# Transposes moved from TensorE to DMAs: gated rows, cached keys and retention keys

### What is the reference?

```python
qa, ka, va, za, qb, kb, vb, zb, ga, gb = layer_inputs(x, norm_g, w_in, ...)      # one projection of rmsnorm(x)
oa = diff_attention(qa, ka (with the cache), va, lam, alibi)                      # 4 heads of 128, two softmaxes each
ob, r = retention(qb, kb, vb, state)                                              # 4 heads of 128, chunks
oa = (rmsnorm(oa, subln_g) * (1.0 - lam_init)).reshape(B, T, W_A) * jax.nn.silu(za)
ob = rmsnorm(ob).reshape(B, T, W_B) * jax.nn.silu(zb)
m = ga * (oa @ w_oa) + gb * (ob @ w_ob)
return x + m @ w_out
```

### Which lines change?

The steps `rt`, `ct`, `oa` and `rb` go from the plan and from all engines. SyncE issues transposing DMAs in their place: from the retention keys to `kbT`, from the cached keys to `kcT` (planned four groups of attention steps ahead instead of two), and from new buffers of gated rows (three for branch A, two for branch B) to `oaT` and `obT`. Branch A is turned unit by unit, one head of up to three blocks at a time, branch B block by block. The vector of the sub-norm, before applied in ScalarE's copy, is multiplied into both halves of the weight `Woa` on VectorE. The first halves of `Woa` and `Wob` move to the place of `Wq`, so they are loaded after the last use of the cache's buffers; `Wout` moves by one place.

```diff
-FLOAT_US = 2.0
+TURN_DMA_US = 1.5
+TURN_LANDS_US = 2.5
...
-            base += [("rv", b), ("rt", b), ("rz", b), ("rs", b), ("ru", b)]
+            base += [("rv", b), ("rz", b), ("rs", b), ("ru", b)]
...
-            for u2, j2 in groups[k + 2] if k + 2 < len(groups) else ():
+            for u2, j2 in groups[k + 4] if k + 4 < len(groups) else ():
                 if u2[0] == "s" and u2[1] < 8 and j2 == 0:
-                    for i in range(2):
-                        put(("ct", u2[1], i))
+                    step("turn_keys", u2[1])
...
-    Woa = [Wv[:, 0:4, :], Wrz[:, 0:4, :]]
-    Wob = [Wv[:, 4:8, :], Wrz[:, 4:8, :]]
-    Wout = [WA[:, i * 4096:(i + 1) * 4096].rearrange("p (k n) -> p k n", k=8) for i in range(2)]
+    Woa = [Wq[:, 0:4, :], Wrz[:, 0:4, :]]
+    Wob = [Wq[:, 4:8, :], Wrz[:, 4:8, :]]
+    Wout = [WA[:, (i + 1) * 4096:(i + 2) * 4096].rearrange("p (k n) -> p k n", k=8) for i in range(2)]
...
+    ar = Area(WA[:, 8192:12288])
+    rows_a = [ar.take(384) for _ in range(3)]
+    rows_b = [ar.take(512) for _ in range(2)]
...
# VectorE
         def gated_b(b):
             c0, nt = blk_info(b)
             e.wait_ge(*at("brs", b))
+            if b >= 3:
+                e.wait_ge(*at("obT", b - 2))
             for h in range(4):
                 gated = gate_s[1][0:nt, h * 128:(h + 1) * 128] if b == 0 else obT[:, h, c0:c0 + 128]
-                ins = e.scalar_tensor_tensor(out=gated, in0=och[h][0:nt, :], scalar=brs[0:nt, h:h + 1], in1=gated,
+                turned = rows_b[b % 2][:, h * 128:(h + 1) * 128] if b else gated
+                ins = e.scalar_tensor_tensor(out=turned, in0=och[h][0:nt, :], scalar=brs[0:nt, h:h + 1], in1=gated,
                                              op0=ALU.mult, op1=ALU.mult)
...
+        def norm_gain(i):
+            e.wait_ge(*at("w", "oab", 0, i))
+            e.tensor_scalar(out=Woa[i], in0=Woa[i], scalar1=gsub, scalar2=None, op0=ALU.mult
+                            ).then_inc(up("gsub_w", "gsub_w", i), 1)
...
# GpSimd
             if last and u[0] == "s" and u[1] < 7:
-                e.wait_ge(*at("ct", u[1], 1))
+                for i in range(2):
+                    e.wait_ge(*at("kcT", u[1], i))
                 e.wait_ge(*at("pv_mm", u, j))
                 load_cache(u[1] + 1)
...
# SyncE
+        def turn_keys(g):
+
+            e.wait_ge(*at("kc", g))
+            for i in range(2):
+                if g:
+                    e.wait_ge(*at("s_mm", ("s", g - 1), 2 * i + 1))
+                e.dma_start_transpose(out=kcT[i].rearrange("p b h k -> p (b h) k"),
+                                      in_=kc[:, 2 * i:2 * i + 2, :].rearrange("p b c -> p (b c)")
+                                      ).then_inc(up("kcT%d" % i, "kcT", g, i, by=16), 16)
+
+        def rk(b, bk):
+            nt = blk_info(b)[1]
+            e.wait_ge(*at("khat", b))
+            if b:
+                e.wait_ge(*at("rs_mm", b - 1))
+            e.dma_start_transpose(out=kbT.rearrange("p (h t) -> p h t", h=4)[:, :, 0:nt], in_=khat[0:nt, :]
+                                  ).then_inc(up("kbT", "kbT", b, by=16), 16)
+
+        def gated_a(u):
+            e.wait_ge(*at("gated_a", u))
...
+            e.dma_start_transpose(out=oaT[:, u[2], c0:c0 + 128 * n].rearrange("p (m t) -> p m t", m=n),
+                                  in_=rows_a[rows_slot[u]][:, 0:128 * n]
+                                  ).then_inc(up("oaT%d" % rows_slot[u], "oaT", u, by=16), 16)
+
+        def gated_b(b):
+            c0, nt = blk_info(b)
+            e.wait_ge(*at("gated_b", b))
+            e.dma_start_transpose(out=obT[:, :, c0:c0 + nt], in_=rows_b[b % 2] if b else gate_s[1][0:NS, :]
+                                  ).then_inc(up("obT%d" % (b % 2 if b else 2), "obT", b, by=16), 16)
```

More of the change, by code:

```diff
@@ L152, in __init__ @@
         self.nbank = {"p": 0, "f": 0, "c": 0}
-        self.postponed = []
-        self.behind_gate = []
     def add(self, *step):
@@ L265, in estimate @@
             return self.estimate_attention(kind, *args)
+        if kind == "turn_keys":
+            on("sp", 2 * TURN_DMA_US)
+            return
         if kind in ("squares", "sf"):
@@ L279, in estimate @@
         b, bk = args[0], args[-1]
-        wide = args[1] if kind in ("oa", "rb") else 1
-        product = on("pe", self.PE_US.get(kind, 0.38) * self.part((kind, *args)) * wide, *self.inputs((kind, *args[:-1])), at("bank", bk))
+        product = on("pe", self.PE_US.get(kind, 0.38) * self.part((kind, *args)), *self.inputs((kind, *args[:-1])), at("bank", bk))
         act = self.ACT_US.get(kind)
         if act:
-            product = on("act", act + 0.37 * (wide - 1), product)
+            product = on("act", act, product)
         if kind in ("za", "rz"):
@@ L287, in estimate @@
         elif kind in self.DVE_US:
-            product = on("dve", self.DVE_US[kind] + 0.27 * (wide - 1), product)
+            product = on("dve", self.DVE_US[kind], product)
         made["bank", bk] = product
         made[(kind, *args[:-1])] = product
-        if kind == "ru":
+        if kind == "rk":
+            made["turned_k", b] = on("sp", TURN_DMA_US, product) + TURN_LANDS_US
+        elif kind == "ru":
             made["state", b + 1] = on("pool", 0.65, product)
@@ L294, in estimate @@
             made["root_b", b] = on("pool", ROOT_US, on("dve", 1.0, product))
-    PE_US = {"za": 1.9, "rk": 1.9, "rv": 1.9, "rz": 1.9, "rq": 0.95, "ro": 0.75, "ct": 0.6}
-    ACT_US = {"za": 0.6, "rz": 0.6, "rv": 0.6, "rq": 0.4, "ro": 0.8, "oa": 0.68}
-    DVE_US = {"rk": 0.7, "rt": 0.42, "rs": 0.7, "ru": 0.9, "rb": 0.42, "ct": 0.69}
+    PE_US = {"za": 1.9, "rk": 1.9, "rv": 1.9, "rz": 1.9, "rq": 0.95, "ro": 0.75}
+    ACT_US = {"za": 0.6, "rz": 0.6, "rv": 0.6, "rq": 0.4, "ro": 0.8}
+    DVE_US = {"rk": 0.7, "rs": 0.7, "ru": 0.9}
     @staticmethod
@@ L306, in inputs @@
         kind, b = f[0], f[1]
-        keys = {"rt": [("rk", b)], "rs": [("rt", b), ("rq", (b + 1) // 2, 3)], "ru": [("rv", b), ("rk", b)],
-                "ro": [("rs", b), ("state", b)], "rb": [("gated_b", b + f[-1] - 1)],
-                "oa": [("gated_a", "sf" if b == 0 else ("p", (b + 1) // 3, 3))]}
+        keys = {"rs": [("turned_k", b), ("rq", (b + 1) // 2, 3)], "ru": [("rv", b), ("rk", b)],
+                "ro": [("rs", b), ("state", b)]}
         return [self.made.get(key, 0.0) for key in keys.get(kind, [])]
@@ L364, in middle @@
         whole_fill = sum(cost(f) for f in base) + 17 * self.PE_US["za"]
-        self.clock = {"pe": 0.0, "act": 0.0, "dve": 0.0, "pool": 0.0}
+        self.clock = {"pe": 0.0, "act": 0.0, "dve": 0.0, "pool": 0.0, "sp": 0.0}
         self.made = {}
@@ L368, in middle @@
         filled = stepped = 0.0
-        heads_left = {t: 4 for t in range(len(TILES))}
         def step(*s):
@@ L389, in put @@
                 self.add("load_gates0")
-            if f[0] not in ("oa", "rb", "ct"):
-                filled += cost(f)
+            filled += cost(f)
         def emit(item):
@@ L400, in emit @@
             elif kind == "gated_b":
[L401 to L404, removed]
-            else:
[L406 to L409, removed]
+                self.on("sp", TURN_DMA_US, self.made["gated_b", u])
+            else:
+                self.on("sp", TURN_DMA_US, self.made["gated_a", u])
         def ready(item):
@@ L433, in wait @@
             bk = 6 + self.nbank["f"] % 2
-            late = FLOAT_US if f[0] in ("oa", "rb") else 0.0
-            return max([self.made.get(("bank", bk), 0.0)] + [x + late for x in self.inputs(f)]) - self.clock["pe"]
+            return max([self.made.get(("bank", bk), 0.0)] + self.inputs(f)) - self.clock["pe"]
         def put_next(limit):
@@ L508, in middle @@
         first_gates = [(self.gate_order()[i], i) for i in range(2)]
-        first_of_b = OUT_TILES[self.PASSES[0][0][0]][0]
         while base or floats or later or gates:
[L511 to L514, removed]
             if not put_next(0.1):
@@ L523, in middle @@
                     else:
-                        self.behind_gate, floats = floats, []
+                        put(floats.pop(0))
                 elif not put_next(3.0):
@@ L555, in output @@
             for _ in range(8 * len(tiles)):
[L556 to L559, removed]
                 self.add("gate", *order[n], n % 2)
-                if n == 0:
-                    for f in self.behind_gate:
-                        self.add(*f, self.bank("f"))
                 n += 1
@@ L732, in _write_program @@
     vb = ar.take(512)
+    last_oc = ar.take(128, F32)
+    ar = Area(WA[:, 8192:12288])
+    rows_a = [ar.take(384) for _ in range(3)]
+    rows_b = [ar.take(512) for _ in range(2)]
     ptile = [ar2.take(768) for _ in range(3)]
@@ L740, in _write_program @@
     Rb = [ar2.take(512) for _ in range(2)]
-    oc = [ar2.take(384, F32), ar.take(128, F32)]
+    oc = [ar2.take(384, F32), last_oc]
     och = [oc[0][:, 0:128], oc[0][:, 128:256], oc[0][:, 256:384], oc[1]]
@@ L767, in unit_keys, with turned_rows @@
```

(85 more changed lines are left out.)

### Where does the old version spend its time?

One profiled execution on the slowest core, in us unless ns is written; L12 is line 12 of the kernel. 1 busy time (PEld: TensorE's weight loads), 2 busy tenths in 40 slices (PEclk: granted clock), 3 DMA queues, 4 the chain that ended last, 5 costly groups with the idle time before them and its releaser, 6 DMA issues.

```text
span 728.7 us, 16904 instructions; the slowest of 8 cores (726.2 to 728.7 us)
## 1 busy us (share of the span) xinstructions
PE 679.3 (93%) x5370; PEld 387.3 (53%) x5370; DVE 351.6 (48%) x978; ACT 375.7 (52%) x732; POOL 221.8 (30%) x585
## 2 busy tenths in 40 slices
PE   3989999899999998999999899999999999999997
PEld 1344555356565655656565565654444545666643
DVE  2585777334646364555745665563232224222243
ACT  3375765577667677666767776662422201333300
POOL 2064444604243241232412333254222201222210
PEclk9999999999999999999999999999999999999999
DMA  8946996695040440404130300039900069600033
GB/s 171 179 129 186 249 247 145 128 166 63 3 59 3 59 54 7 60 2 59 21 40 1 67 2 3 1 49 163 203 6 1 0 189 275 187 1 1 1 115 131
DMA packets 40776, 62.48 MB, mean 86 GB/s; under 512 B 19121, under 2 KB 21297, under 8 KB 39922
## 3 DMA queue, kind: packets, MB, share of 16 engines
q0 software_dynamic: 23136, 25.33, 24.8%
q1 hardware_dynamic: 17554, 36.08, 15.4%
HBM read 68.77 MB, written 17.83 MB: 119 GB/s over the span
## 4 chain that ended last, share of the span: by engine, by line
PE 79%; ACT 6%; DVE 6%; issue 5%; DMA 2%; POOL 1%; DVEq 0%; ACTq 0%; POOLq 0%
PE psall L800 14%; PE psall L828 12%; PE psall L1094 8%; PE psall L1062 8%; PE psall L1068 8%; PE psall L1083 8%; PE psall L931 7%; PE psall L891 5%; PE psall L970 3%; ACT TMP L1194 2%; DMA WB<-w_in 2%; PE psall L873 1%; PE psall L817 1%; ACT TMP L1214 1%; PE psall L956 1%
## 5 line engine op out<-in xcount | busy, mean ns | idle before, releaser
L1194 ACT ACTIVATE TMP<-psall,consts 128x768 bf16<-128x768 f32 (+2 forms) x204 | 160.0, 829 | 34.5 <-PE psall L873 19.1
L1586 DVE SCALAR_TENSOR_TENSOR TMP<-TMP,psall 128x512 f32<-128x512 f32 (+2 forms) x80 | 47.4, 595 | 114.5 <-PE psall L1083 55.8
L828 PE MATMUL psall<-WA,XNT 128*128 128x512 bf16 (+1 forms) x408 | 97.3, 393 | 3.8 <-DVE XNT L1329 3.7
L800 PE MATMUL psall<-WB,XNT 128*128 128x512 bf16 (+1 forms) x408 | 96.4, 379 | 4.0 <-DVE TMP L1426 1.6
L1792 POOL TENSOR_TENSOR KVQ<-TMP 128x512 bf16<-128x512 f32 (+2 forms) x40 | 43.1, 1078 | 148.1 <-DVE TMP L1586 148.1
L931 PE MATMUL psall<-KVQ,TMP 128*128 128x129 bf16 x1088 | 85.5, 222 | 2.9 <-DVE TMP L1535 1.6
L1263 ACT ACTIVATE TMP<-psall,consts 128x512 f32<-128x512 f32 (+2 forms) x40 | 24.5, 613 | 106.0 <-PE psall L1062 75.2
L931 PEld LDWEIGHTS psall<-KVQ,TMP 128*128 128x128 bf16 x1088 | 66.1, 98 | 23.6 <-issue 19.0
L828 PEld LDWEIGHTS psall<-WA,XNT 128*128 128x128 bf16 (+1 forms) x408 | 39.8, 101 | 50.9 <-issue 11.2
L891 PE MATMUL psall<-KVQ 64*128 64x384 bf16 (+2 forms) x408 | 54.0, 312 | 8.1 <-ACT TMP L1194 5.7
L800 PEld LDWEIGHTS psall<-WB,XNT 128*128 128x128 bf16 (+1 forms) x408 | 37.7, 98 | 42.3 <-issue 5.9
(11 more groups left out here) (167 smaller groups left out, 1094.3 us busy)
## 6 DMA issues: line engine op xcount, KB each, us to landing
OAB<-x_p SPq DMA_DIRECT2D x15, 512.0 KB, 8.1
y_p<-KVQ SPq DMA_DIRECT2D x24, 256.0 KB, 2.7
KVQ<-x_p SPq DMA_DIRECT2D x9, 512.0 KB, 6.6
k_p<-TMP SPq DMA_DIRECT2D x16, 256.0 KB, 3.0
v_p<-TMP SPq DMA_DIRECT2D x16, 256.0 KB, 4.6
WB<-w_in POOLq DMA_DIRECT2D x16, 256.0 KB, 7.3
WA<-ck POOLq DMA_DIRECT2D x8, 512.0 KB, 7.1
WA<-cv POOLq DMA_DIRECT2D x8, 512.0 KB, 10.0
```

What stands on the lines that cost most here:

```text
L800: ins = e.matmul(banks[bk][0:nt, :], lhsT=XNT[:, kc_, c0:c0 + nt], rhs=Wt[:, kc_, :], start=(kc_ == 0), stop=(kc_ == 7))
L828: ins = e.matmul(banks[bk][0:nt, :], lhsT=XNT[:, c, c0:c0 + nt], rhs=Wt[:, c, :], start=(c == 0), stop=(c == 7))
L1194: ins = e.activation(out=p[:, 0:768].rearrange("p (c n) -> p c n", c=2)[:, :, c0:nq], in_=two[:, :, c0:nq], func=AF.Exp, bias=btab[:, col: ...
L1586: e.scalar_tensor_tensor(out=u[i][:, 0:n], in0=th[i][:, 0:n], scalar=1.0, in1=banks[4 * half + 2 + m][:, 0:n], op0=ALU.add, op1=ALU.mult). ...
```

### How long did it take before?

| What | Value |
|---|---|
| median of 3 runs | 735.13 us (733.84 to 736.94) |
| span of the profiled execution | 728.7 us (cores 726.2 to 728.7) |
| TensorE (PE) busy | 679.3 us, 93% |
| ScalarE (ACT) busy | 375.7 us, 52% |
| VectorE (DVE) busy | 351.6 us, 48% |
| GpSimd (POOL) busy | 221.8 us, 30% |
| share of the last chain: PE, ACT, DVE, DMA | 79%, 6%, 6%, 2% |

### Faster or slower?

The kernel now needs 0.8% more time.

The changed kernel takes 741.08 us (median of 10 runs) against 735.07 us before: ratio 1.008, 95% interval 1.0056 to 1.0104. It is slower by 0.8%, where 721 us was forecast.

The account below looks back on a forecast made before the run. TensorE was taken to bound the kernel where the change acts. 735.1 us less 18.7 for transposes removed plus 5 for new waits gave 721 us, with 710 to 743 in 8 of 10 cases.

Parts of the forecast that it names:

- new waits: TensorE waiting for data turned by DMAs, over the whole kernel: 5 us in sum.
- the term for the end of the middle stage: Last retention block: a longer tail, partly behind two gate products, costing up to 3 us.
- the price of a DMA: No row showed a transposing DMA; nearest were SyncE's plain 256 KB stores, 3.0 us, and the 512 KB cache load, 7.1 us.
- The latency of a transpose: A transposing DMA of the 128 to 256 KB turned here was estimated to take 3 to 5 us.
- the interval between keys and scores: Middle stage: two products of 1.74 us and about as much attention, some 7 us, cover most retention-key transposes.
- The other side: Transposing DMAs of 9 us or more hold up SyncE: 17 waits of 2 us, as much in cached keys; near 755 us; slower 0.21.
- The saving: 332 transposes of 0.056 us leave TensorE, 18.7 us, nearly all in stages that TensorE bounds.

### Why was the prediction wrong?

The prediction said: 332 transposes of 0.056 us leave TensorE where it is the bound, 18.7 us; new waits give back 5 us; 721 us. Measured were 741.08 us against 735.07 before.

**The step that failed is the term for the end of the middle stage.** It allowed "up to 3 us" for a longer tail of the last retention block, partly behind two gate products. In its place TensorE stood still for 19.9 us there, waiting for the DMA that turns gated rows of the attention branch (those of the retention branch, ordered before it, landed only half a us earlier); from the first gate product of the last stage to its first output product it took 26.97 us, and 9.45 before, 17.5 us more. The cause is that these last transposes are ordered by SyncE just behind 4 MB of weights that GpSimd orders for the last stage, and the DMA engines are full with them: the transpose that TensorE waited for held SyncE for 12.5 us in its issue, where 1.2 is usual, and landed after 22.9 us. With those loads moved away from that place, and nothing else changed, the kernel took 719.55 us against 734.92 before, the wait was gone and the issues took 1.2 us again. The same move in the kernel without the change left it at 734.93 us. That is the main cause of the measured outcome: not the price of a transposing DMA, but what else is in flight when the last ones are issued.

**The row that would have told it was in the trace of before.** The prediction read the DMA share as 0.31 and then 0.01 and stopped at 480 us. The next stretches of 20 us stand at 0.68 and 1.03, and a store of 256 KB that SyncE issued there took 25.7 us to land. Nobody waited for it, so it cost nothing then. The prediction took the price of a DMA from the stores of the keys, of the same size, which landed in 3.0 us (median) in the first stage, and applied it to the end of the middle stage. A high DMA share alone doesn't tell the late DMAs: it was 0.54 to 0.86 from 30 to 140 us, where those stores ran. At the end 4 MB of loads had been ordered in one go just ahead.

**The latency of a transpose was no higher than estimated elsewhere.** 3 to 5 us were estimated; the medians over the run are 2.4 us for retention keys, 2.8 for gated rows and 4.1 for cached keys. In the middle stage of the changed kernel no wait of TensorE for a turned key is in the list of waits of the slowest core. That the interval between keys and scores covers them held.

**The other side was named with the wrong place.** The prediction's way to be slower was a transpose of 9 us or more, slow because it moves short pieces, that makes TensorE wait 17 times in the middle stage, with one late transpose holding up the next on SyncE. Short pieces did come (63249 DMA packets under 512 bytes, 19121 before), but the medians above stayed at 2.4 to 4.1 us. Late ones did hold up the next, but in two issues at the end, not all along. The price given for that way, near 755 us, also doesn't come out of its own terms: 17 waits of 2 us and as much again are 68 us, and 735.1 - 18.7 + 68 is 784.

**The saving was over-sized.** Of the 332 transposes 300 stood ahead of the last stage, 16.8 us at 0.056 each; the middle stage shrank by 11.55. Of the 5.25 us that are missing, 3.95 are idle time: TensorE stood idle for 23.57 us of that stage before and for 27.52 after. Its waits for VectorE's sums of the attention grew from 4.1 to 7.8 us, those for VectorE's products of the gates from 2.0 to 4.3 and the one for a weight from 0.2 to 1.9, while some smaller ones went. The other 1.3 us are busy time, which fell by 15.50 us only; the mean granted clock of the stage was 0.98 after and 1.00 before, which fits, but no run separates these causes. With only the keys on DMAs the kernel took 729.35 us, 5.6 us less than before, where 11.0 were expected.

With the collision removed the whole change was worth 15.4 us, near the 14 that the prediction's sum had. That is partly luck: the saving was smaller than 18.7 us, and TensorE waited 0.7 us for turned data on the slowest core, not the 5 allowed for.

On the collision the Trainium skill's page "DMA: Bandwidth & Descriptors", section "Issuing engines are not separate DMA queues", says that DMAs started by different engines run on the same 16 DMA engines and interleave. The trace agrees that they share: the store of the retention state, issued by SyncE, took 26.1 us beside GpSimd's loads and 2.3 us once they were moved.

### What carries over to other kernels?

When a step moves from a compute engine to a DMA, look up what else is in flight in each stretch where the step will run, above all at the seams between stages, where weights of the next stage are ordered in bulk. A slow DMA that nobody waits for, already in the old trace, shows about the price that a new one will pay there (here 25.7 us, and then 22.9 and 27.7). Move bulk loads behind the last small DMA that the path needs, or well ahead of it, if their first use leaves room: here that turned 741.08 us into 719.55 and cost the old kernel nothing.

### What did the runs show of the hardware?

A DMA ordered behind bulk loads can be late twice. With 4 MB of loads ordered just ahead, two transposes blocked the issuing engine SyncE in their issue (12.50 and 6.28 us instead of 1.2), so the next ones in order weren't even ordered, and they landed late (22.9 and 10.9 us instead of 2.4 to 4.1). A short issue is no sign of an early landing: the store and the transpose ordered first behind the loads were issued in 0.40 and 1.93 us and landed after 26.1 and 27.7.

A transposing DMA of 128 x 512 elements of 2 bytes took 1.19 us to issue and 2.4 us to land (medians of the retention keys); a plain copy of the same 128 KB from one buffer on the chip to another took 0.70 and 2.6, and the plain store of 256 KB 0.40 and, with the loads moved, 2.3. The Trainium skill's page "Advanced Engine Details and Errata", section "X-Bar Transpose (TRN2)", says that transposing DMAs are as fast as regular ones. For the landing these rows agree; the issue took 1.7 times that of the copy.

After TensorE had stood still for 19.9 us, eight matmuls took 3.57 us and the eight after them 1.96, where 1.73 is usual: the granted clock was 0.50 from 500 to 510.7 us, the lower of its two levels (1.2 of 2.4 GHz). That made the wait some 2 us dearer than it looks.
